# Order within a round of interleaved attention: values and denominators ahead of the next two units' scores

**Profiler page.** One profiled execution on the slowest core, in us unless ns is written; L12 is line 12 of the kernel. 1 busy time (PEld: TensorE's weight loads), 2 busy tenths in 40 slices (PEclk: granted clock), 3 DMA queues, 4 the chain that ended last, 5 costly groups with the idle time before them and its releaser, 6 DMA issues.

```text
span 2374.8 us, 35694 instructions; the slowest of 8 cores (2372.8 to 2374.8 us)
## 1 busy us (share of the span) xinstructions
PE 2321.1 (98%) x12360; PEld 1087.7 (46%) x12360; DVE 938.6 (40%) x1475; ACT 796.2 (34%) x1233; POOL 330.8 (14%) x630
## 2 busy tenths in 40 slices
PE   6999989999999999999999999999999999999997
PEld 3444444444445444454444444444444444444443
DVE  5533462452344523444234542345423453224513
ACT  2323452531245212452125421254213542215411
POOL 1111111111111111111111111111111111111110
PEclk9999999999999999999999999999999999999999
DMA  9999879799986999869998699986999869997596
GB/s 190 178 171 156 149 115 152 120 178 174 165 149 107 188 171 163 144 107 193 172 158 144 111 196 172 159 138 106 198 172 163 134 117 181 159 153 126 85 170 152
DMA packets 97084, 364.35 MB, mean 153 GB/s; under 512 B 11152, under 2 KB 11408, under 8 KB 95888
## 3 DMA queue, kind: packets, MB, share of 16 engines
q0 software_dynamic: 90144, 327.39, 84.4%
q1 hardware_dynamic: 6768, 34.66, 4.5%
HBM read 672.59 MB, written 16.78 MB: 290 GB/s over the span
## 4 chain that ended last, share of the span: by engine, by line
PE 88%; DVE 5%; DMA 3%; ACT 2%; issue 2%; DVEq 0%; ACTq 0%; SPq 0%; POOLq 0%
PE ps L945 26%; PE ps L864 25%; PE ps L861 25%; PE ps L1092 2%; DMA wr<-w 2%; PE ps L922 2%; PE ps L897 2%; PE ps L926 1%; PE ps L1046 1%; PE ps L984 1%; PE ps L1068 1%; PE ps L1076 1%; DVE ptmp L677 1%; DVE apT L688 1%; DVE ptmp L680 1%
## 5 line engine op out<-in xcount | busy, mean ns | idle before, releaser
L861 PE MATMUL ps<-hT,wr 128*128 128x512 bf16 x2816 | 667.0, 380 | 19.9 <-DMA wr<-w 18.9
L864 PE MATMUL ps<-hT,wr 128*128 128x512 bf16 x2816 | 665.2, 379 | 0.0
L945 PE MATMUL ps<-hid,wr 128*128 128x512 bf16 x2816 | 625.3, 379 | 0.0
L362 POOL DMA_DIRECT2D wr<-w x624 | 329.4, 528 | 2002.8 <-PE ps L864 1029.0
L654 DVE TENSOR_TENSOR hid<-sg,ps 128x512 bf16<-128x512 f32 x330 | 226.9, 688 | 769.0 <-PE ps L864 726.8
L421 ACT ACTIVATE sg<-ps 128x512 f32<-128x512 f32 x330 | 195.3, 596 | 808.3 <-PE ps L861 805.8
L861 PEld LDWEIGHTS ps<-hT,wr 128*128 128x128 bf16 x2816 | 275.5, 98 | 354.0 <-issue 23.7
L864 PEld LDWEIGHTS ps<-hT,wr 128*128 128x128 bf16 x2816 | 275.5, 98 | 332.1
L945 PEld LDWEIGHTS ps<-hid,wr 128*128 128x128 bf16 x2816 | 268.7, 98 | 325.5 <-issue 11.5
L387 ACT ACTIVATE sqr<-xres 128x512 f32<-128x512 f32 x224 | 139.3, 626 | 344.7 <-DVE xres L665 311.2
L665 DVE SCALAR_TENSOR_TENSOR xres<-ps,xres 128x512 f32<-128x512 f32 x128 | 87.7, 685 | 231.6 <-PE ps L945 231.3
(11 more groups left out here) (67 smaller groups left out, 1127.7 us busy)
## 6 DMA issues: line engine op xcount, KB each, us to landing
wr<-w POOLq DMA_DIRECT2D x624, 512.0 KB, 8.4
y<-xres SPq DMA_DIRECT2D x32, 512.0 KB, 12.9
xres<-x SPq DMA_DIRECT2D x7, 2048.0 KB, 15.6
xres<-x SPq DMA_DIRECT2D x4, 512.0 KB, 11.3
etab<-biasT SPq DMA_DIRECT2D x1, 1024.0 KB, 14.5
poolw_s<-poolw POOLq DMA_DIRECT2D x1, 128.0 KB, 24.6
cb_s<-cb POOLq DMA_DIRECT2D x1, 64.0 KB, 8.0
invc_s<-invc SPq DMA_DIRECT2D x1, 32.0 KB, 8.5
```

The costliest lines, as they stand in the source:

```text
L362: e.dma_start(out=wr[:, u % NW, :], in_=w_h[source(u)]).then_inc(s_w[u % NW], 16)
L861: ins = e.matmul(bank[b], lhsT=w[:, c, :], rhs=h[:, c, :], start=(c == 0), stop=(c == NDC - 1))
L864: ins = e.matmul(bank[b + 1], lhsT=w[:, NDC + c, :], rhs=h[:, c, :], start=(c == 0), stop=(c == NDC - 1))
L945: ins = e.matmul(bank[6 + d % 2], lhsT=blocks(unit_at["dn", i, f, t // 16])[:, t % 16, :], rhs=hid[:, fc, :], start=(fc == 0), stop=(fc == ...
```

**Old kernel.**

| | before |
|---|---|
| time, median of 3 | 2375.93 us (2375.62 to 2376.74) |
| time of the profiled execution | 2376.38 us |
| its span on the slowest core | 2374.8 us |
| busy PE, share of the span | 2321.1 us, 98% |
| busy DVE | 938.6 us, 40% |
| busy ACT | 796.2 us, 34% |
| chain that ended last: PE, DVE, DMA, ACT | 88%, 5%, 3%, 2% |
| scores, L897 | 664 matmuls |
| values, L922 | 664 matmuls, 72.9 us busy, 1.1 us idle before them |
| denominators, L926 | 664 matmuls, 70.9 us busy |

**Computes.**

```python
def one_chunk(c):                       # 64 queries, 576 keys: own chunk and the 8 before
    qb = lax.dynamic_index_in_dim(qc, c, axis=1, keepdims=False)
    kb = lax.dynamic_slice_in_dim(kp, c * CHUNK, BAND, axis=1)
    vb = lax.dynamic_slice_in_dim(vp, c * CHUNK, BAND, axis=1)
    s = jnp.einsum('bqhd,bkhd->bhqk', qb, kb).astype(jnp.float32) * scale + bias
    valid = (c * CHUNK + kpos - pad) >= 0
    s = jnp.where(valid[None, None], s, NEG_INF)
    p = jax.nn.softmax(s, axis=-1)
    return jnp.einsum('bhqk,bkhd->bqhd', p.astype(vb.dtype), vb)
```

**Modification.** Within a round TensorE now issues the values and denominators first and the scores of the next two units after them. The programs of ScalarE and VectorE, the units of each round and the buffers stay as they are.

```diff
                         if t + 1 in steps:
                             scored, weighed = steps[t + 1]
+                            for k in weighed:
+                                values(k)
                             for k in scored:
                                 scores(k)
-                            for k in weighed:
-                                values(k)
```

**After the run.** The edit cost 0.81% of the run time.

With the new order the kernel takes 2396.25 us (2395.49 to 2396.45); the ratio to the kernel before is 1.0081, 95% interval 1.0065 to 1.0097, which is 15 to 23 us, 19.3 in the middle. The profiled execution took 2396.37 us with a span of 2394.8 us. In the profiled executions the mean granted clock of TensorE is 0.995 or 0.996 of full speed on every core, before and after, so the loss is not the clock's.

What follows compares the result with a forecast made beforehand. TensorE, busy almost without a gap, was taken as the bound, so new waits add to the end. Middle tiles 13.7, last 3.8 and first 1 us sum to 18.5; leaning a little below, it predicted 2392 us, range 2384 to 2398.

Steps and rivals of the forecast that it cites:

- A pair's first values need 4.86 us from the start of the scores, wake-up included: Where a round ends a pair: two exps, logarithm, inverse, scaling delay the next pair's values until 4.86 us after scores began.
- A middle tile has 4.10 us left, so each end costs 0.76 us, 13.7 us in all: Six middle tiles, three pair ends each: scores 0.54 plus down matmuls 3.56 leave 4.10 of 4.86 us needed; 13.7 us lost.
- The last tile pays 1.55 us an end: Last tile, 12 down matmuls a round: 3.31 us free, three ends cost 4.7 us, less some 0.9 waited before: 3.8.
- The first tile about 1 us: First tile, where exps are shorter: waits at its pair ends estimated at 1 us.
- Other rounds stay hidden: Rounds without a pair's end need only exp and bias, ending well under 4 us after the scores: no added wait.
- The switches of shape cost the same in either order: Switches between the three shapes of matmul on TensorE stay three a round; no difference counted.
- The way to the other side: cheaper switches, 17 us, for 2374 us: Rival: entering rounds with values saves 0.25 us in each of some 68 rounds, cancelling the waits and more; no separate chance.
- Some 12 us if the wake-up is not paid elsewhere; hence a little below the full sum: Total loss is some 12 us, not 18.5, if the last tile's wake-up is absent elsewhere; forecast leaned a little below 18.5.

**Why the prediction was right, and a little low.**

The main cause: the new order leaves TensorE 1.1 to 1.5 us less work between a round's scores and the next round's values, and the chain that must fit in between, two exps, logarithm, inverse and scaling, no longer fits where a pair ends. TensorE now waits for the scaling 24 times, 18.5 us of idle time where 0.9 us stood before, and the kernel takes 19.3 us longer (ratio 1.0081 [1.0065, 1.0097]). With the logarithm, the inverse and the scaling moved ahead of the exps and biases, and the order on TensorE as the change has it, these waits were gone and the kernel took 2379.9 us, 3.3 above before: six smaller waits of the values for biases that now come later, 2.8 us, were new.

Two small times come up in the points. After a stretch of down matmuls the record hides 0.07 us of each wait, because its modelled end lies that much behind the time at which what follows without a wait starts (3.63 us against 3.56). The wake-up is the time from the end of the scaling's record to the start of the values that waited for it.

Point by point:

- *A pair's first values need 4.86 us from the start of the scores, wake-up included.* Read off the last tile, where the kernel before already waited. Right: after the change it is 4.85 to 4.88 us at the three ends of a pair in the fourth of the eight tiles, and 4.86 at the second and third end of the last tile.
- *A middle tile has 4.10 us left, so each end costs 0.76 us, 13.7 us in all.* Right: a round behind such an end grew from 5.54 to 6.29 us, 0.75 us. The 18 ends of the six middle tiles show 12.7 us of idle on core 1 (14 of them 0.68 or 0.69 us, the others 0.72 to 0.90), 14.0 with what the record hides.
- *The last tile pays 1.55 us an end.* Nearly right: idle times of 1.63, 1.55 and 1.54 us, with the hidden 0.07 each 1.61 to 1.70; less the 1.3 us that it waited before, by the same count, 3.6 us net against the forecast 3.8.
- *The first tile about 1 us.* Its three waits are 0.31, 0.52 and 0.31 us, 1.35 with what the record hides.
- *Other rounds stay hidden.* Right: the 18.5 us are all waits for the scaling; none of the values for exp or bias shows.
- *The switches of shape cost the same in either order.* Right: a round without an end of a pair takes 5.10 us before and after. The Trainium skill says that a change of tiling mode drains TensorE (TensorEngine Tiling (Array Packing), Key Properties). That fits a cost of about 0.1 us for the switch away from the down matmuls (16 of them take 3.56 us up to the next shape, 16 of the same size followed by their like 3.46); that this 0.1 us is a drain, no run here shows. Three switches a round stay three.
- *The way to the other side: cheaper switches, 17 us, for 2374 us.* The runs show nothing of it, by the same 5.10 us. Its sum doesn't hold either: 17 us would not have cancelled the 18.5 us of waits "and more", but have left some 2377 us.
- *Some 12 us if the wake-up is not paid elsewhere; hence a little below the full sum.* This step was off, by a small amount. The values start 0.36 us behind the end of the scaling's record at most of the 24 ends (0.35 to 0.45 at all of them), in the first and the middle tiles as in the last. The sum of the terms, 18.5 us, was nearly right (14.0 + 3.6 + 1.35 = 19.0 by the rows of core 1, of 19.3 measured); leaning to 2392 us below it was not borne out.

With the old order put back alone in the rounds that end a pair, the kernel took 2383.9 us: that gives most of the loss back, although six of the nine mixed rounds (those with both scores and values) of a middle tile kept the new order. One more logarithm in the chain cost 13.8 us with the new order, 1.6 of them by a dip of TensorE's clock, and 4.2 us with the old: the old order had time to spare at most ends of a pair, the new one has none.

**What to carry to other kernels.**

In software-pipelined code for an engine that is never idle, the order of two independent pieces of its work sets how much time the other engines have between a producer and its consumer: add up the work that stays between the two in either order, and hold it against the longest chain that has to fit, not against the usual one. A wait that already shows in one corner of the kernel, here a last tile with shorter rounds, gives that chain's length with the wake-up included. If values are to go first, what their denominators feed has to go first on the other engines as well; here that brought back 16 of the 19.3 us, and not all, since it delays what stood there before.

**What the runs showed of the hardware.**

With one more logarithm of the same denominators put into the chain, two logarithms of 128x512 on ScalarE, where the second needs nothing of the first, start 0.48 us apart (1039.40, 1039.88); the inverse that needs the logarithm's result starts 0.71 us after it (1039.88, 1040.59), although each record is 0.60 to 0.63 us long. A change of function does not look like the reason (the inverse is an exp of the logarithm with its sign turned): a logarithm starts 0.90 us behind an exp of 128x1024 (1033.53, 1034.43), and an exp 0.92 us behind another (1032.61, 1033.53). A record's length is thus neither what an added operation costs nor what a dependent one waits; here the dependence goes with a difference of 0.23 us. I had priced the added logarithm by the dependent distance, 0.70 us, where it made each wait 0.49 us longer (0.68 to 1.17 us); so the forecasts of what it costs came out too high.

In the same kernel, behind waits of 2.12, 2.32 and 2.03 us in the last tile, TensorE's granted clock fell to about the lower of its two levels, 1.2 GHz, for some 3.4 us (0.52 of full speed from 2246.80 to 2250.20 us on core 2), which cost 1.6 us; whether the waits brought it about was not tested. Without the added logarithm the waits there are 1.54 to 1.63 us, and the granted clock stays at 1.00.
